# Reordered start, attention fill and final norm of a three-layer float32 transformer kernel

**Profiler page.** One profiled execution on the slowest core, in us unless ns is written; L12 is line 12 of the kernel. 1 busy time (PEld: TensorE's weight loads), 2 busy tenths in 40 slices (PEclk: granted clock), 3 DMA queues, 4 the chain that ended last, 5 costly groups with the idle time before them and its releaser, 6 DMA issues.

```text
span 1478.7 us, 20276 instructions
## 1 busy us (share of the span) xinstructions
PE 1441.9 (98%) x7064; PEld 1138.8 (77%) x7064; DVE 776.2 (52%) x1389; ACT 604.5 (41%) x1092; POOL 597.8 (40%) x332
## 2 busy tenths in 40 slices
PE   6989999999999999999999999999999999999996
PEld 5757888888888888556888888888877877776885
DVE  4774542225444587886542223444477547676434
ACT  5444432222222346874422222222264435554332
POOL 3433264444444445511544444444434642222440
PEclk9999999999999999999999999999999999999998
DMA  5212233322333222210233332223214331121221
GB/s 219 73 58 70 86 114 99 99 89 97 99 99 99 92 92 74 78 37 15 87 99 99 99 95 92 97 99 99 98 58 129 129 100 60 56 72 44 73 70 57
DMA packets 36625, 129.56 MB, mean 88 GB/s; under 512 B 4048, under 2 KB 4176, under 8 KB 36560
## 3 DMA queue, kind: packets, MB, share of 16 engines
q1 hardware_dynamic: 35136, 124.80, 25.7%
q10 hardware_dynamic: 1424, 3.90, 0.7%
HBM read 126.58 MB, written 2.10 MB: 87 GB/s over the span
## 4 chain that ended last, share of the span: by engine, by line
PE 91%; DVE 5%; ACT 2%; issue 1%; POOL 0%; DMA 0%; ACTq 0%; DVEq 0%; SPq 0%
PE bank L669 26%; PE bank L671 26%; PE bank L670 26%; PE bank L781 4%; PE bank L806 3%; PE bank L825 3%; PE bank L741 1%; DVE tmp L1767 1%; PE bank L1125 1%; PE bank L730 1%; PE bank L752 0%; DVE rms L1688 0%; ACT tmp L1297 0%; POOL w L651 0%; DVE opC L1656 0%
## 5 line engine op out<-in xcount | busy, mean ns | idle before, releaser
L651 POOL TENSOR_TENSOR w<-raw,w 128x1024 fp32r<-128x1024 f32 (+1 forms) x328 | 597.6, 1837 | 847.8 <-ACT w L1234 471.0
L669 PE MATMUL bank<-opC,w 128*128 128x512 f32 x624 | 253.5, 406 | 12.6 <-DVE opC L1656 10.6
L671 PE MATMUL bank<-opC,w 128*128 128x512 f32 x624 | 245.3, 393 | 0.0
L670 PE MATMUL bank<-opC,w 128*128 128x512 f32 x624 | 244.9, 392 | 0.0
L1844 DVE TENSOR_TENSOR mlp_op<-arena,mlp_op 128x512 fp32r<-128x512 f32 x64 | 140.9, 2205 | 182.6 <-ACT mlp_op L1354 182.6
L1326 ACT ACTIVATE w<-raw 128x1024 fp32r<-128x1024 f32 x126 | 133.2, 1057 | 239.4 <-PE bank L671 239.4
L669 PE MATMUL bank<-mlp_op,w 128*128 128x512 f32 x544 | 211.9, 390 | 1.5 <-ACT arena L1447 1.5
L671 PE MATMUL bank<-mlp_op,w 128*128 128x512 f32 x544 | 211.7, 389 | 0.0
L670 PE MATMUL bank<-mlp_op,w 128*128 128x512 f32 x544 | 211.7, 389 | 0.0
L1837 DVE TENSOR_TENSOR tmp<-tmp,rms 128x512 f32<-128x512 f32 x64 | 52.8, 825 | 213.7 <-ACT tmp L1334 213.2
L669 PE MATMUL bank<-opA,w 128*128 128x512 f32 x416 | 162.8, 391 | 0.0
(11 more groups left out here) (231 smaller groups left out, 1898.5 us busy)
## 6 DMA issues: line engine op xcount, KB each, us to landing
raw<-stream_dram SPq DMA_DIRECT2D x232, 512.0 KB, 3.4
out_t_dram<-arena SPq DMA_DIRECT2D x8, 256.0 KB, 2.2
x<-x_t_dram SPq DMA_DIRECT2D x4, 256.0 KB, 5.7
x<-x_t_dram ACTq DMA_DIRECT2D x4, 256.0 KB, 6.9
rope<-ropes_dram ACTq DMA_DIRECT2D x2, 512.0 KB, 6.8
con<-consts_dram ACTq DMA_DIRECT2D x1, 993.5 KB, 8.2
arena<-p_t_dram ACTq DMA_DIRECT2D x1, 512.0 KB, 3.7
par<-params_dram ACTq DMA_DIRECT2D x1, 253.5 KB, 3.9
```

The source lines that it names most:

```text
L651: low = pool.tensor_tensor(w_lo[:, j, part], raw[:, j, part], w_hi[:, j, part].bitcast(F32), ALU.subtract)
L669: pe.matmul(out, wh, hi, start=first, stop=False)
L670: pe.matmul(out, wh, lo, start=False, stop=False)
L671: return pe.matmul(out, wl, hi, start=False, stop=last)
```

**Timings so far.**

| what | value |
|---|---|
| median of three runs | 1478.89 us (1477.04 to 1478.93) |
| the profiled execution | 1480.55 us, span 1478.7 us |
| TensorE matmuls (PE) | busy 1441.9 us, 98% |
| VectorE (DVE), ScalarE (ACT), GpSimd (POOL) | 776.2, 604.5, 597.8 us |
| chain that ended last | PE 91%, DVE 5%, ACT 2% |
| matmul 128 x 512 on the mixers' operand (`opC`), high by low | 392 ns mean |
| mean granted TensorE clock | 0.994 of full speed |

**Task.**

```python
def first_block(x, ...):
    for layer in range(2):
        if layer == 0:
            x = x + even_mixer(rmsnorm(x, e_norm_mix), ...)
        else:
            x = x + odd_mixer(rmsnorm(x, o_norm_mix), ...)
        x = x + sq_relu_mlp(rmsnorm(x, norm_mlp[layer]), ...)
    return rmsnorm(x, final_norm)

def even_mixer(h, w_in, sink, w_pool, pool_scale, w_out):
    q, k, v, u = split(h @ w_in)
    ya = windowed_gqa(rope(q), rope(k), v, sink)        # 8 heads
    yb = multiscale_pool(u, w_pool, pool_scale)         # 4 groups of 128
    return concatenate([ya, yb]) @ w_out

def second_block(x, p, ...):
    u = _rmsnorm(x, norm_mix) @ w_in
    y_a = a_b * _short_conv(a_c * a_h, conv_w, conv_b) * silu(a_z)   # 256 wide
    y_b = _nsa(...) * silu(n_z)
    y_c = _dilated_mixer(d_q, d_k, d_v) * silu(d_z)
    h = x + concatenate([y_a, y_b, y_c]) @ w_out
    h = h + sigmoid(h @ w_ple_gate) * (p @ w_ple_proj)
    return _rmsnorm(h, norm_final)
```

**Modification.**

`e_pace` goes from 5 x 10, 4, 6 x 6, 5 ... products to 5 x 10, 2, 7, 7, 6 x 4, 5 .... In the first head, the two matmuls with the high weight part run first for operand tiles 0 and 1, then the low-part matmuls of both, then the other six operand tiles as before. The second half of the input is loaded by SyncE's queue instead of ScalarE's. In the last attention, the second of two gated convolution tiles is made one step's place later. In the final norm the sum over seven tiles goes to TensorE without the last tile's squares, which follow from their own buffer; the root's table is loaded ahead, behind the last sigmoid; output tiles 0 and 1 are scaled by their gain on ScalarE early and by the row factors on GpSimd, from a second spread copied to SBUF; the stores follow in another order.

```diff
-    return 5 if step < 10 else 4 if step == 10 else 6 if step < 17 else 5
+    return 5 if step < 10 else 2 if step == 10 else 7 if step < 13 else 6 if step < 17 else 5
...
+Y_SHARED = (0, 1)
+Y_ORDER = (2, 3, 4, 5, 0, 6, 7, 1)
 OUT2_HEAD = [(i, k) for ks in ((2, 3, 5, 6, 7), (0, 1)) for i in range(HEAD) for k in ks]
...
         ls_max, ple_sig = sem("ls_max"), sem("ple_sig")
+        gained, row_again, row_copied, y_shared = sem("gained"), sem("row_again"), sem("row_copied"), sem("y_shared")
         vstep, y_ready, stored = sem("vstep"), sem("y_ready"), sem("stored")
...
         def _(sp):
-            for what, n in (("x", 0), ("w", 0), ("x", 1), ("w", 1), ("w", 2), ("x", 2), ("x", 3), ("w", 3)):
+            for what, n in (("x", 0), ("w", 0), ("x", 1), ("w", 1), ("w", 2), ("x", 2), ("x", 3), ("x", 4), ("x", 5), ("x", 6), ("x", 7),
+                            ("w", 3)):
                 if what == "x":
...
-            for m in range(KT):
-                sp.wait_ge(y_ready, m + 1)
+            for m in Y_ORDER:
+                if m in Y_SHARED:
+                    sp.wait_ge(y_shared, Y_SHARED.index(m) + 1)
+                else:
+                    sp.wait_ge(y_ready, m + 1 - len(Y_SHARED))
                 sp.dma_start(out_t[P * m:P * (m + 1), :], arena[:, m, :]).then_inc(stored, 16)
...
                         low.then_inc(lo_made, 1)
+            pool.wait_ge(gained, len(Y_SHARED))
+            pool.wait_ge(row_copied, 1)
+            for m in Y_SHARED:
+                pool.tensor_tensor(arena[:, m, :], x[:, m, :], rms[:, 0, :], ALU.mult).then_inc(y_shared, 1)
...
                 t0, b0 = TILE0[stage], SUB0[stage] // SUBS
-                for k in range(KT):
+                late_lo = 2 if stage == "ein" else 0
+                for k in range(late_lo):
+                    need_split(op, k)
+                    hi, lo = splits[op, k]
+                    for i in range(HEAD):
+                        if k == 0:
+                            pe.wait_ge(hi_made, b0 + i + 1)
+                        wh = w_hi[:, (b0 + i) % RING, P * k:P * (k + 1)]
+                        pe.matmul(bank[4 + (t0 + i) % 4][:, :], wh, hi, start=k == 0, stop=False)
+                        pe.matmul(bank[4 + (t0 + i) % 4][:, :], wh, lo, start=False, stop=False)
+                for i in range(HEAD if late_lo else 0):
+                    pe.wait_ge(lo_made, b0 + i + 1)
+                    for k in range(late_lo):
+                        pe.matmul(bank[4 + (t0 + i) % 4][:, :], w_lo[:, (b0 + i) % RING, P * k:P * (k + 1)], splits[op, k][0],
+                                  start=False, stop=False)
+                for k in range(late_lo, KT):
                     need_split(op, k)
...
             linear("ple", ple_operand, subs=lambda i: 2 if i % 2 else 8)
-            norm_sums("out")
+            new = SQ0["out"] + KT - 1
+            for ready, squares, last in ((sq_used, square_sum("out"), False), (sq_ready, tmp[:, 4 + new % 2, :], True)):
+                pe.wait_ge(ready, new + last)
+                for t in range(TT):
+                    mm = pe.matmul(bank[0][:, t:t + 1], squares[:, P * t:P * (t + 1)], c("ones"),
+                                   start=not last and t == 0, stop=last and t == TT - 1, skip_group_check=True)
+            mm.then_inc(sums_full, 1)
             norm_spread("out")
+            for t in range(TT):
+                mm = pe.matmul(bank[3][:, P * t:P * (t + 1)], rtok[:, NORM["out"], t:t + 1].broadcast_to([P, P]), ident,
+                               start=True, stop=True)
+            mm.then_inc(row_again, 1)
...
+            def root_table(name):
+                nc.scalar.activation(unread[:, NORM[name]:NORM[name] + 1], c("ones"), ACT.Sqrt)
+
             def root(name, n):
-
-
-                nc.scalar.activation(unread[:, NORM[name]:NORM[name] + 1], c("ones"), ACT.Sqrt)
+                if name != "out":
+                    root_table(name)
                 order = [n for n, _ in NORMS if n != "mix2"]
...
                 act.wait_ge(x_in[m], 16)
-                if m == 0:
-                    for i in range(4, KT):
-                        act.dma_start(x[:, i, :], x_t[P * i:P * (i + 1), :]).then_inc(x_in[i], 16)
                 if m == 3:
...
                 if name == 1:
-                    for i in range(2):
-                        act.wait_ge(src_ready, 21 + i + 1)
-                        act.wait_ge(acc_full, z_tile(1) + 1)
-                        hi_of("conv2", i, z2(4 + i))
+                    conv_part(0)
+
+            def conv_part(i):
+                act.wait_ge(src_ready, 21 + i + 1)
+                act.wait_ge(acc_full, z_tile(1) + 1)
+                hi_of("conv2", i, z2(4 + i))
...
                 if step >= 1:
+                    if 1 in Z_DONE[step - 1]:
+                        conv_part(1)
                     prepare(block0 + Z_BLOCKS[step - 1] + RING - 1)
...
                 nc.scalar.activation(tmp[:, m % 2, :], tmp[:, m % 2, :], ACT.Sigmoid).then_inc(ple_sig, 1)
+                if m == KT - 1:
+                    root_table("out")
                 act.wait_ge(z_ready, TILE0["ple"] + 2 * m + 2)
                 square("out", m, x[:, m, :])
+                if m in (2, 3):
+                    i = Y_SHARED[m - 2]
+                    nc.scalar.activation(x[:, i, :], x[:, i, :], ACT.Copy, scale=g("g_out", i)).then_inc(gained, 1)
             root("out", D)
+            act.wait_ge(row_again, 1)
+            nc.scalar.activation(rms[:, 0, :], bank[3][:, :], ACT.Copy).then_inc(row_copied, 1)
...
-            def attention(family, evacuate, beside=lambda step: None, behind=lambda step: None):
+            def attention(family, evacuate, beside=lambda step: None, behind=lambda step: None, put_off=lambda step: None):
                 units, u0 = FAMILY[family], UNIT0[family]
...
                         shares(step - NORM_LAG)
+                    put_off(step)
                     if family != "last":
...
+            def conv_out(j):
+
+                dve.wait_ge(silu_done, 7 + j)
+                step(TTn(z2(4 + j), z2(4 + j), z2(j), ALU.mult))
+                STT(z2(4 + j), z2(4 + j), 0.5, z2(6 + j), ALU.mult, ALU.mult).then_inc(src_ready, 1)
+
+            def put_off_last(s):
+
+                if s and 1 in Z_DONE[s - 1]:
+                    conv_out(1)
+
             def after_evict(name):
...
                     dve.wait_ge(z_ready, z_tile(1) + 1)
-                    for j in range(2):
-                        dve.wait_ge(silu_done, 7 + j)
-                        step(TTn(z2(4 + j), z2(4 + j), z2(j), ALU.mult))
-                        STT(z2(4 + j), z2(4 + j), 0.5, z2(6 + j), ALU.mult, ALU.mult).then_inc(src_ready, 1)
+                    conv_out(0)
...
             step(nc.vector.memset(cmpv[:, :], 0.0))
-            attention("last", last_out, behind=behind_last)
+            attention("last", last_out, behind=behind_last, put_off=put_off_last)
             lo_of("nsa2", 0, z2(20))
...
                 nc.vector.tensor_copy(tmp[:, m % 2, :], src[:, :]).then_inc(z_ready, 1)
+                if m == KT - 1:
+                    add_square("out", m - 1)
                 src = taken("ple", 2 * m + 1)
...
                 TTn(x[:, m, :], x[:, m, :], tmp[:, 2, :], ALU.add).then_inc(z_ready, 1)
-                if m:
+                if 0 < m < KT - 1:
                     add_square("out", m - 1)
-            add_square("out", KT - 1)
             k = NORM["out"]
...
             dve.wait_ge(rms_full, k + 1)
-            for m in range(KT):
+            for m in range(len(Y_SHARED), KT):
                 STT(arena[:, m, :], x[:, m, :], g("g_out", m), bank[1][:, :], ALU.mult, ALU.mult).then_inc(y_ready, 1)
```

**After the run.** About level: a run takes 0.17% less time than it did.

The changed kernel takes 1476.11 us (median of 20 runs, 1473.30 to 1476.44) against 1478.87 us before (median of 20 runs): a ratio of 0.9983, 95% interval 0.9976 to 0.9989. That is 2.76 us, 0.17%, where 5.3 us had been forecast.

A forecast was written before the change was run, and what follows sets the result against it. The order of matmuls on TensorE, busy 98% of the span, was taken as the bound; gains of 2.5, 1.0, 0.2, 1.2 and 0.4 us sum to 5.3, taking 1478.9 to 1473.6 us, between 1470.4 and 1476.6.

The forecast's parts named there:

- the start: Kernel's beginning: high-part products first and input issues moved to SyncE give up to 2.8 us, counted as 2.5 us.
- the first attention: First attention stage: a 2.1 us TensorE wait goes, some comes back as another wait, gain 1.0 us.
- the moved convolution tile: Last attention: second convolution tile one place later on VectorE and ScalarE, gain 0.2 us.
- the tail: After the last product, all serial: 1.2 us from squares and sums, some 0.4 us from outputs on GpSimd.
- little of this ends a TensorE wait: Last attention: moving the second convolution tile was claimed to shorten TensorE's waits little, 0.2 us.
- the two waits for GpSimd's low parts: First operand's matmuls: waits costing 2.0 us should go, as 12 matmuls need no low weight part.
- the first operand would be ready 0.8 us sooner: Kernel's beginning: four input issues holding ScalarE's queue 1.80 us go to SyncE, readying the first operand 0.8 us sooner.
- a pooled tile's low part: First attention stage: TensorE's single 2.1 us wait, to be avoided by two products fewer in that step.
- The addition of 0.7 us: Final norm: the last squares no longer pass through this addition, part of a 1.2 us gain.
- half of the sums: Final norm: half of the sums' 1.05 us is done early, part of a 1.2 us gain.
- the two output tiles given to GpSimd: Final norm: two of VectorE's eight outputs move, behind a second spread, copy and products of about 1 us; gain some 0.4 us.

**Why the prediction was right in direction and twice too large.**

The time fell by 2.76 us (ratio 0.9983, 0.9976 to 0.9989). Forecast were 5.3 us, made of 2.5 at the start, 1.0 in the first attention, 0.2 for the moved convolution tile and 1.6 in the tail. The direction and the range held, but the fall stays inside 0.2%, to which a chance of only 0.14 had been given; three terms were too large and one far too small. That the total stayed in the range, 0.5 us from its upper end, is partly luck: what the start did not give was in part made up by a term given almost nothing and, as far as the profiles tell, by stretches at half clock that the forecast did not count.

**The main cause: the convolution tile, which had been given 0.2 us.** In the last attention VectorE made two convolution tiles in one place, in front of the softmax minima that TensorE waited for. With the second tile put one place later, two waits of TensorE (0.88 us for VectorE's minimum, 0.66 for ScalarE's copy behind it) shrink to one of 0.44, and the stage takes 358.6 to 358.7 us in all five profiles with the move, against 359.9 to 360.0 in four with the old place where the clock stayed up: 1.25 us off the path, in each. In the two other profiles with the old place the clock fell to half behind the two waits, and the stage took 361.5 us, 1.6 more. Moved alone in the kernel before, the tile brought the time to 1475.20 us from 1478.76, a ratio of 0.9983 (0.9974 to 0.9992); by the means that is 2.57 us, as much as the whole change (2.71). No other part alone gave a fall clear of its interval. The step of the prediction that failed here is "little of this ends a TensorE wait", for which it named no row; the timeline at that step shows both waits behind VectorE's two tiles. What the runs do not show is that the whole change needs this part: without it the time was as short, which is taken up below.

**The start: 2.5 us forecast, nothing at an equal clock.** The step was that the two waits for GpSimd's low parts (2.0 us) would go, with 12 matmuls that need no low part, and that the first operand would be ready 0.8 us sooner. The waits went, but six matmuls later TensorE stood before the second operand tile: 2.34 us for VectorE. In both orders six matmuls had run by 15.3 us. VectorE was late because GpSimd worked beside it: the same operation took 2.83 us then and 0.74 once GpSimd was done, and the copy ahead of it took 2.59 us, for 0.41 in the old order. The Trainium skill, "GPSIMD Engine Reference", section 1 "Specifications", says that GpSimd shares its SBUF interfaces with VectorE and that they contend when VectorE's instruction runs in a two-port performance mode or has two inputs in SBUF; the trace agrees for the operation with two inputs, with those 2.83 and 0.74 us. Nor was the first operand ready sooner, though ScalarE began on it 0.8 us sooner (TensorE's first matmul at 10.08 us for 9.97): VectorE's part of it, beside GpSimd too, took 2.25 us, for 1.33 before.

What does move the start is when TensorE's clock goes from its lower level (1.2 GHz) to its upper (2.4 GHz). With the old start the first norm's root came at 28.71, 28.75, 29.63, 29.97, 30.06 and 30.17 us for a rise at 18.5, 18.7, 20.5, 21.2, 21.3 and 21.5 us; with the new start at 28.57 and 29.63 for 18.2 and 20.5. These lie on one line: at a rise of 20.5 us both starts give 29.63. The changed kernel's own two profiles show a rise at 13.7 and at 20.5 us, and six and 18 slow matmuls. The Trainium skill, "TensorE: Matmul & The Clock Gate", section "Part 1: The HAM clock gate", says that "the default state is throttled, and activity releases the throttle", and that the number of slow matmuls at the start differs from run to run of the same kernel; the traces agree, with those counts. With the new start alone the kernel took 1477.61 us against 1478.76, ratio 1.0000 (0.9991 to 1.0009); the whole change without it, 1476.07 against 1478.87, ratio 0.9982 (0.9973 to 0.9991). One thing stays open: in two of four profiles with the new start the clock was up before 14 us, once only to fall again at 16.3, and in none of the six with the old start and no warm-up. If the new start often brings an early rise, it is worth something that way, but not the 2.5 us forecast: the interval of the start alone ends at 1.3 us either way.

**The first attention: 1.0 us forecast, 0.1 at an equal clock.** The step was that the wait of 2.1 us for a pooled tile's low part would go and about half of it come back. It went, and a wait of 1.9 us for VectorE, ahead of the rotation of a query tile, stands in its place. Where the clock stays up the stage takes 148.54 to 148.59 us with the new pace and 148.68 to 148.70 with the old. With the new pace alone the kernel took 1476.99 us against 1477.77 (ratio 0.9992, 0.9983 to 1.0001). That is more than 0.1, and it comes through the long executions: none of the eleven took over 1477.55 us, while 7 of 15 of the kernel before beside them took 1478.92 to 1480.27. It fits a stretch at half clock near 106 us, worth 1.2 to 1.6 us, that three of six profiles with the old pace and one of five with the new have.

**The tail: 1.6 us forecast, about 0.5 at an equal clock.** From TensorE's last long product to the end it takes 14.7 to 15.6 us in five profiles with the old final norm (mean 15.1) and 13.2 to 15.1 in six with the new (mean 14.1). About half of that difference is the clock, which falls at another place in each: the last sums take between 1.05 and 1.87 us, the spread between 1.16 and 2.08. Where both ran wholly at half clock the end takes 15.5 and 15.6 us with the old norm and 15.1 with the new. The addition of 0.7 us went off the path, as forecast. But no half of the sums did: the last tile's squares need as many matmuls as the total did, 1.05 us at the upper clock as before. And the two output tiles given to GpSimd lose time instead of winning 0.4: its products take 1.25 us each instead of the estimated 1 and end 0.9 us behind VectorE's six, and the last store lands later (2.8 us at most for a store, 2.2 before). From the end of the spread to the end of the span it takes 8.3 us, 8.0 before. Alone, the new final norm brought 1478.55 us against 1478.76, ratio 0.9994 (0.9985 to 1.0003).

**The sum, and what stays open.** At an equal clock the profiles give 1.25 us (tile), 0.5 (final norm), 0.1 (pace) and 0 (start): about 1.85 us of the 2.76 measured. The other 0.9 is not shown by any pair of profiles; when the clock stands at half is the likely part. The stretches at half clock are of the right size (1.2 to 1.6 us each, and with the moment of the first rise up to 2.8 us, from a root at 27.35 to one at 30.17), the profiles show that they differ between executions of one kernel, and the executions of the kernel before fall into two groups in which the longer times go with the lower clock (49 of 87 at 1478.69 to 1480.49 us and 0.994, the rest at 1476.61 to 1477.77 and 0.995 or 0.996). Which stretches the single executions of the other kernels have is not known, as each kernel left one or two profiles; so this part is argued, not shown.

The parts' times do not add up either. Alone, by the means, the tile brings 2.57 us, the pace 1.07, the final norm 0.78 and the start 0.27, together 4.7 where the whole brings 2.71; each has an interval of about 1.3 us either way. The change without the convolution tile is as fast (1476.14 us against 1479.12, ratio 0.9982, 0.9973 to 0.9991) as the whole change, though its profile shows the 1.25 us back, and the tile with the final norm, without start and pace, is at least as fast (1474.03 against 1479.12, ratio 0.9976, 0.9965 to 0.9986). So the tile alone is enough for a fall of this size, but no run shows how much of it the whole change owes to the tile.

**What to carry to other kernels.**

When a wait is taken away by putting other work first, look for what releases that other work: here the second operand came at the same moment as the third block of low weights in the old order, and six matmuls had run by then in either order. A term of a few microseconds is best read from the step itself in the timeline, what stands ahead of the awaited instruction on its engine, and not from waits summed by line: a move of 1.4 us of VectorE's work behind two softmax minima was worth more than a new start. Where the times of one kernel fall into groups, look at them one by one: a median can jump from one group to the other, as with the tile alone, where the medians differ by 3.56 us and the means by 2.57. Where the granted clock differs between two traces, compare stage by stage with the clock beside it before giving the difference to the change: here 5.6 us between two traces stood for 2.76 between the medians.

**What the runs showed of the hardware.**

- TensorE's clock fell to its lower level behind short waits. Two waits of 0.88 and 0.66 us with little work between them were followed by half clock from 1356.1 to 1359.5 us, and a wait of 2.07 us by half clock from 106.8 to 110.2 us; in other executions nearly the same waits (2.08 us near 105 us, in three profiles) were followed by none.
- The 87 executions of the kernel before fall into two groups with nothing between: 49 at 1478.69 to 1480.49 us, with a mean granted clock of 0.994, and 38 at 1476.61 to 1477.77, with 0.995 or 0.996.
- A warm-up of TensorE ahead of the first product, on a zeroed tile, brought the clock up at 6.7 us, but it fell back at 10.1 us, at the first products with their waits, and rose again at 20.4 us. The kernel with it took 1477.07 us against 1478.76, ratio 0.9993 (0.9984 to 1.0002).
- VectorE's copy and scaled subtraction over 128 x 512 elements took 2.59 and 2.83 us while GpSimd subtracted beside them; the subtraction took 0.74 us afterwards. In the tail, where VectorE's products read one operand from PSUM, six of them took 4.04 us, 0.67 each, as the eight before had (5.35), though GpSimd worked beside them for the last 1.6 us.
